# A hybrid decoder step on one NeuronCore: all filler products of ones by ones on TensorE are taken out

## The chip, the core and the metric

One NeuronCore of a Trainium2 chip runs the whole program. The metric is device time in microseconds, the median of several runs. TensorE's clock is granted at one of two levels, 1.2 GHz or 2.4 GHz; the profile shows it as a share, 0.50 or 1.00, and as a mean where a stretch holds both. In this text "cold" is the lower level and "warm" the upper one.

## The reference, cut to what matters

The program computes one inference step of a decoder with two layers, for 528 prompt tokens (16 of them learned) and 8 running sequences of one token each. The work that matters here:

```python
def layer(x, p, mixer):
    x = post_norm(x, 0.5 * swiglu(x, p['ffn1_up'], p['ffn1_down']), p['ln_g'][0], p['ln_b'][0])
    parts = split_in(x @ p['w_in'] + p['b_in'])
    y, state = mixer(parts, p)          # mLSTM branch and latent attention branch, merged
    x = post_norm(x, y, p['ln_g'][1], p['ln_b'][1])
    x = post_norm(x, 0.5 * swiglu(x, p['ffn2_up'], p['ffn2_down']), p['ln_g'][2], p['ln_b'][2])
```

The mLSTM branch of the prompt is a recurrence over chunks of tokens, four heads at once; that of the 8 samples is one step per sequence on its own matrix state. The attention branch is causal attention over the 528 tokens (8 heads), and for the samples attention over 4096 cached positions each. No result of a filler product is read by anything.

## The kernel before, in words

Each engine has a program of its own, written out by hand in order; engines meet only through semaphores. TensorE's program is the block from L637 on. A float32 weight product is made of three products of rounded parts (high by high, high by low, low by high), all issued by `product` (L636 in the profile): these are the feed-forward layers, the input projections, the merge and the output projection. SyncE streams the weights into four slots, ScalarE (L1171) and VectorE (L1502) split them into parts.

A layer runs in this order on TensorE:

- `ffn`, 11 double tiles up and 8 tiles down, then `norm`: ones-by-data products for the mean (L671) and the variance (L676). What follows `norm` needs the normalised rows `x_hi`, `x_lo`, which VectorE (L1550, L1554) and ScalarE (L1202) make in eight pieces; the next `product` waits for them piece by piece.
- the input projections, then `mlstm`: transposes (L726, L732), and the loop over NCH = 6 chunks of 88 tokens. `chunk_in(c)` makes the decay rows (L742, L744, L745), the query-key products (L748), the transposed keys (L750) and the broadcast weights (L755). ScalarE copies those (L1285), VectorE makes `q_w` and `q_wn` (L1651, L1652). The body then makes the sums (L770), the new state (L772), and the outputs (L774, L777, L778). `chunk_in(c + 1)` stands in the program right behind chunk c's last product L778.
- still in `mlstm`, the 8 samples: per sample b the products L799 and L800 (8 rows by 512 columns) broadcast the value, VectorE updates the sample's state with three operations (L1674, L1676, L1678), and for sample b - 1 eight products of one column (L805) read the new state. Then per head the normalisation: means L814, variances L821.
- `mla_prompt`: root-mean-square sums L830, the rotation of the shared key L834, its transposes L717 and L718 (`turn_kv`), then four head pairs. A pair is weight products (L636), rotation L863, and attention in 12 blocks: scores L895, L892 and L893 with the mask product L897, maximum on VectorE (L1747), exponential on ScalarE (L1367), transposes of the probabilities L908, products with the values L917. L929 transposes the values.
- `mla_samples`: transposes L953 of a weight, which ScalarE copies (L1382), products L959, the loop over cached pages (L971, L986, L989, L1007), and the join of the partial results (from L1052), which waits for weights from VectorE (L1825) before L1066.
- merge, output projection, `norm`, the second `ffn` and `norm`. After the second layer the result is transposed out (L1150).

The change concerns `keep_warm` (L658 to L664) and its calls. `keep_warm(bank, count)` issues `count` products of a 128x128 block of ones (read as bfloat16) by 256 columns of ones, into a PSUM bank that holds nothing at that moment. The products carry no semaphore wait and no increment. They stand in TensorE's program, so what follows them is issued behind them. Its calls, with the count of products:

| place | products per call | calls per layer |
|---|---|---|
| `norm`, after the variance sums | 20 | 3 |
| `chunk_in`, between L750 and L755 | 5 | 6 |
| `mlstm`, after the first `chunk_in` | 24 | 1 |
| `mlstm`, after L778, ahead of `chunk_in(c + 1)` | 5 | 5 |
| samples, between L800 and L805 | 12 | 8 |
| after L834 | 20 | 1 |
| head pair, after the first score | 4 | 4 |
| head pair, after the second score | 12 | 4 |
| after L953 | 22 | 1 |
| join, after L1061 | 30 | 1 |

Together that is 371 per layer, 742 in all.

Of the kernel before, what the change touches and what calls it, by code (L numbers as in the profile page):

```python
# [27 lines left out]
BF16 = mybir.dt.bfloat16  # L28
# [5 lines left out]
P = 128  # L34
# [73 lines left out]
def hybrid_decoder_program(nc, A, O):  # L108
    ctx = ExitStack()
    with ctx:  # L110
# [30 lines left out]
        ones = place("ones", [P, P], F32)  # L141
# [162 lines left out]
        ps = ctx.enter_context(nc.psum_tensor("ps", [P, 8, 512], F32))  # L304
# [315 lines left out]
        def _(pe):  # L620
# [34 lines left out]
                ins.then_inc(x_turned, 1)  # L655
            pe.wait_ge(const_loaded, 16 * 5)

            def keep_warm(bank, count, first=0, cols=256):  # L658

                warm = ones[:, :].bitcast(BF16)
                for _ in range(count):
                    mm(ps[:, bank, first:first + cols], warm[:, 0:P], warm[:, 0:cols], start=True, stop=True, skip_group_check=True)  # L664

            def norm(l, k):

                pe.wait_ge(summed, l * 6 + 2 * k + 2)
                for part in range(2):
                    for half in range(2):  # L670
                        ins = mm(ps[:, 4 + half, 0:HT], ones[:, :], tmp[:, part, half * HT:(half + 1) * HT], start=part == 0, stop=part == 1)  # L671
                ins.then_inc(mean_done, 1)
                for nt in range(KT):
                    pe.wait_ge(squared, l * 24 + 8 * k + nt + 1)
                    for half in range(2):
                        ins = mm(ps[:, 6 + half, 0:HT], ones[:, :], sq_t[:, nt, half * HT:(half + 1) * HT], start=nt == 0, stop=nt == KT - 1)  # L676
                ins.then_inc(var_acc, 1)
                keep_warm(0, 20)

            def ffn(l, f, k_up, k_dn, x_needed):  # L680
                with pe.Fori(0, FT // 2) as i:
# [38 lines left out]
            def mlstm(l):  # L720
# [17 lines left out]
                def chunk_in(c):  # L738

                    sl = slice(c * CH, (c + 1) * CH)  # L740

                    mm(ps[0:CH, 0, 0:HA * CH], row_a[:, sl], ident[0:HA, 0:HA].unsqueeze(2).to_broadcast([HA, HA, CH]), start=True, stop=False)  # L742
                    for h in range(HA):
                        mm(ps[0:CH, 0, h * CH:(h + 1) * CH], ident[0:HA, h:h + 1].to_broadcast([HA, CH]), row_p[:, sl], start=False, stop=False)  # L744
                    mm(ps[0:CH, 0, 0:HA * CH], ident_b[:, :], mask_b[:, :].unsqueeze(1).to_broadcast([CH, HA, CH]), start=False, stop=True).then_inc(ch_in, 1)  # L745

                    for h in range(HA):
                        mm(ps[0:CH, 1, h * CH:(h + 1) * CH], qk[:, HA + h, sl], qk[:, h, sl], start=True, stop=True)  # L748
                    for h in range(HA):
                        ins = turn(ps[0:CH, 6, h * P:(h + 1) * P], qk[:, HA + h, sl], ident[:, :])  # L750
                    ins.then_inc(ch_in, 1)
                    keep_warm(2, 5)

                    for h in range(HA):
                        ins = mm(ps[:, 2 + h // 2, (h % 2) * 2 * CH:(h % 2 + 1) * 2 * CH], ident[0:HA, h:h + 1].to_broadcast([HA, P]), row_we[:, :, sl], start=True, stop=True)  # L755
                    ins.then_inc(ch_in, 1)
# [3 lines left out]
                    return ps[:, 7, h * (DK + 2):(h + 1) * (DK + 2)] if h < HA - 1 else ps[:, 4, HA * CH:HA * CH + DK + 2]  # L760

                chunk_in(0)
                keep_warm(5, 24)
                for c in range(NCH):


# [10 lines left out]
                        mm(ps[:, 4, h * CH:(h + 1) * CH], c_st[:, h, 0:DK], q_w[:, h, :], start=False, stop=True, skip_group_check=True)  # L777
                    mm(ps[:, 5, 0:HA * CH], ones[:, :], q_wn[:, :, :], start=False, stop=True, skip_group_check=True).then_inc(ch_out, 1)  # L778
                    if c + 1 < NCH:
                        keep_warm(0, 5)  # L780
                        chunk_in(c + 1)

                pe.wait_ge(ch_done, l * NCH + NCH)
# [10 lines left out]
                for b in range(DEC + 1):  # L794
                    if b < DEC:
                        if b >= 2:
                            pe.wait_ge(c_new, l * DEC + b - 1)
                        row_b = ident_r[:, b:b + 1].to_broadcast([DEC, P])
                        mm(ps[:, 5 + b % 2, :], row_b, v_hi[:, :, :], start=True, stop=False)  # L799
                        mm(ps[:, 5 + b % 2, :], row_b, v_lo[:, :, :], start=False, stop=True).then_inc(c_vb, 1)  # L800
                        keep_warm(1, 12, 256)
                    if b:
                        pe.wait_ge(c_new, l * DEC + b)
                        for h in range(HA):
                            ins = mm(ps[:, 7, h * DEC + b - 1:h * DEC + b], c_smp[:, (b - 1) % 4, h, :], qk[:, h, NP_TOK + b - 1:NP_TOK + b], start=True, stop=True)  # L805
                        ins.then_inc(c_read, 1)
# [17 lines left out]
            def mla_prompt(l):  # L824
# [8 lines left out]
                for half in range(2):  # L833
                    ins = mm(ps[0:QK_DIM, 4 + half, 0:HT], rot_m[:, :], misc[:, half * HT:(half + 1) * HT], start=True, stop=True)  # L834
                ins.then_inc(kr_rot, 1)
                keep_warm(6, 20)
                pe.wait_ge(rms_norm, l * 5 + 5)
                pe.wait_ge(kr_done, l + 1)
                for c in range(NCH + 1):
# [14 lines left out]
                def head_pair(i, first):  # L854
# [67 lines left out]
                    pe.wait_ge(q_roped, l * 8 + i * 2 + 1)  # L922
                    pe.wait_ge(qkv_read, l * 16 + i * 4 + 3)
                    score(0)
                    keep_warm(7, 4)

                    pe.wait_ge(qkv_read, l * 16 + i * 4 + 4)
                    for c in range(NCH):
                        ins = turn(ps[0:CH, 6 + c // 4, (c % 4) * P:(c % 4 + 1) * P], v_p[:, c * CH:(c + 1) * CH], ident[:, :])  # L929
                    ins.then_inc(v_turned, 1)  # L930
                    score(1)
                    keep_warm(4, 12)
                    for n in range(N):
                        turn_probs(n)
                        if n + 2 < N:
# [10 lines left out]
            def mla_samples(l):  # L946
# [5 lines left out]
                    for r in range(2):  # L952
                        ins = turn(ps[0:NOPE, h // 2, (h % 2) * KV_RANK + r * P:(h % 2) * KV_RANK + (r + 1) * P], uk[:, r, h * NOPE:(h + 1) * NOPE], ident[:, :])  # L953
                ins.then_inc(uk_turned, 1)
                keep_warm(6, 22)
                pe.wait_ge(uk_read, l + 1)
                for r in range(2):
                    for h in range(HB):
# [100 lines left out]
                pe.wait_ge(j_sread, l + 1)  # L1059
                pe.sem_inc(waited, 1)  # L1060
                turn(ps[0:DEC, 1, 2 * P:2 * P + 32], j_sn[:, :], ident[0:32, 0:32]).then_inc(j_turned, 1)  # L1061
                keep_warm(4, 30)
                pe.wait_ge(j_weights, l + 1)
                pe.sem_inc(waited, 1)
                for part in range(2):
# [865 lines left out]
```

## Time and profile before

| | |
|---|---|
| median of 3 runs | 3398.93 us (3389.02 to 3408.89) |
| profiled execution, its own time | 3408.58 us |
| its span from first to last instruction | 3406.4 us |
| mean granted clock of TensorE | 0.964 |
| TensorE busy, matmuls | 3222.7 us (95%), 27800 instructions |
| TensorE busy, weight loads | 3014.7 us (89%) |
| VectorE, ScalarE, GpSimd busy | 1360.0, 1061.2, 133.6 us |
| mean DMA rate | 87 GB/s |

Times in the rows are microseconds from the start of the span, durations too; "x8" is a count of merged instructions, and the duration then reaches from the first start to the last end. A float32 product appears as two records. The bracket at the end of a row says how long the engine stood idle before it and what released it.

### The profile page before, as it was taken

Reading aid. Unit: us, or ns where it says so; the run is one execution under the profiler, and the core shown is the slowest. Engines: PE = TensorE matmul, PEld = TensorE weight load, DVE = VectorE, ACT = ScalarE, POOL = GpSimd, SP = SyncE. Lnnn points to the kernel's source line nnn. Section 1 sums busy time; section 2 is a strip of 40 time slices with the busy share of each in tenths; the row PEclk is TensorE's granted clock in tenths of the full one; section 3 lists DMA queues with packets and bytes.
Section 4 is the critical chain, followed back from the end, with each engine's and each line's share of the span. In section 5 each row is a group of like instructions: output and inputs, shape, how many; then the busy total and the mean of one; then the engine's idle time right before and its main releaser. Section 6 shows DMA issues by size and latency. Waiting matters only on the chain.

```text
span 3406.4 us, 68469 instructions
## 1 busy us (share of the span) xinstructions
PE 3222.7 (95%) x27800; PEld 3014.7 (89%) x27800; DVE 1360.0 (40%) x1874; ACT 1061.2 (31%) x1555; POOL 133.6 (4%) x168
## 2 busy tenths in 40 slices
PE   8999999989998999999999999999899999899997
PEld 7999989767777998999999999987677789899996
DVE  3333345366333454333333334444653334533334
ACT  3222134134343323222232222331534433222213
POOL 0000000000330000000000000000013200000000
PEclk9999999689998999999999999997999989999999
DMA  5332321021561332232232222301125423232321
GB/s 133 90 89 79 84 72 47 1 62 36 207 237 49 89 93 68 86 88 85 63 101 86 85 85 63 94 23 45 22 100 221 162 74 96 63 88 87 89 86 55
DMA packets 443324, 296.49 MB, mean 87 GB/s; under 512 B 24327, under 2 KB 430571, under 8 KB 434985
## 3 DMA queue, kind: packets, MB, share of 16 engines
q1 hardware_dynamic: 430265, 217.05, 22.7%
q0 software_dynamic: 12928, 77.64, 6.1%
q8 instruction: 89, 1.46, 0.2%
q14 instruction: 42, 0.34, 0.0%
HBM read 286.44 MB, written 8.34 MB: 87 GB/s over the span
## 4 chain that ended last, share of the span: by engine, by line
PE 88%; DVE 5%; ACT 4%; issue 2%; DMA 0%; ACTq 0%; SPq 0%; DVEq 0%
PE ps L636 66%; PE ps L971 3%; PE ps L986 2%; PE ps L664 2%; PE ps L1007 2%; PE ps L676 1%; PE ps L917 1%; DVE x_lo L1554 1%; PE ps L989 1%; PE ps L908 1%; PE ps L755 1%; PE ps L895 1%; ACT prob L1367 1%; DVE att_nm L1747 1%; PE ps L1023 1%
## 5 line engine op out<-in xcount | busy, mean ns | idle before, releaser
L1502 DVE TENSOR_TENSOR w_lo<-w_raw,w_hi 128x1024 fp32r<-128x1024 f32 x436 | 533.5, 1225 | 1032.4 <-ACT w_hi L1171 1027.8
L636 PE MATMUL ps<-x_hi,w_hi 128*128 128x268 f32 x4032 | 839.7, 290 | 26.1 <-DVE x_lo L1554 17.7
L1171 ACT ACTIVATE w_hi<-w_raw 128x1024 fp32r<-128x1024 f32 x436 | 460.8, 1058 | 1188.6 <-PE ps L636 1175.8
L636 PE MATMUL ps<-x_lo,w_hi 128*128 128x268 f32 x4032 | 830.4, 287 | 0.0
L636 PE MATMUL ps<-x_hi,w_lo 128*128 128x268 f32 x4032 | 829.0, 287 | 0.0
L636 PEld LDWEIGHTS ps<-x_hi,w_hi 128*128 128x128 f32 x4032 | 632.1, 189 | 34.1 <-DVE x_lo L1554 24.7
L636 PEld LDWEIGHTS ps<-x_lo,w_hi 128*128 128x128 f32 x4032 | 634.6, 190 | 0.0
L636 PEld LDWEIGHTS ps<-x_hi,w_lo 128*128 128x128 f32 x4032 | 631.5, 189 | 0.0
L636 PE MATMUL ps<-h_hi,w_hi 128*128 128x268 f32 x1408 | 289.9, 288 | 5.0 <-issue 2.8
L636 PE MATMUL ps<-h_hi,w_lo 128*128 128x268 f32 x1408 | 290.8, 288 | 0.0
L636 PE MATMUL ps<-h_lo,w_hi 128*128 128x268 f32 x1408 | 289.4, 287 | 0.0
L636 PEld LDWEIGHTS ps<-h_hi,w_hi 128*128 128x128 f32 x1408 | 221.3, 189 | 5.6 <-issue 5.6
L636 PEld LDWEIGHTS ps<-h_hi,w_lo 128*128 128x128 f32 x1408 | 221.1, 190 | 0.0
L636 PEld LDWEIGHTS ps<-h_lo,w_hi 128*128 128x128 f32 x1408 | 220.8, 189 | 0.0
L1211 ACT ACTIVATE tmp<-ps 128x536 f32<-128x536 f32 x88 | 54.4, 618 | 376.5 <-PE ps L636 376.5
L1563 DVE TENSOR_TENSOR tmp<-tmp,ps 128x536 f32<-128x536 f32 x88 | 62.7, 713 | 255.3 <-PE ps L636 255.3
L1799 DVE COPY ckv_t<-ps 128x512 f32<-128x512 f32 x128 | 88.5, 692 | 176.5 <-PE ps L971 176.5
L664 PE MATMUL ps<-ones 128*128 128x256 bf16 x742 | 104.7, 296 | 0.0
L664 PEld LDWEIGHTS ps<-ones 128*128 128x128 bf16 x742 | 75.7, 105 | 25.8 <-issue 11.4
L986 PE MATMUL ps<-ckv_t,q_cur 128*32 128x128 f32 x2048 | 82.7, 279 | 11.8 <-ACT ckv_t L1396 6.6
L1396 ACT ACTIVATE ckv_t<-ps 128x512 f32<-128x512 f32 x128 | 73.1, 599 | 58.1 <-PE ps L971 58.1
L986 PEld LDWEIGHTS ps<-ckv_t,q_cur 128*32 128x32 f32 x2048 | 49.2, 109 | 37.8 <-issue 29.5
(369 smaller groups left out, 3667.5 us busy)
## 6 DMA issues: line engine op xcount, KB each, us to landing
w_raw<-in_ffn_up SPq DMA_DIRECT2D x180, 512.0 KB, 3.8
w_raw<-in_w_in SPq DMA_DIRECT2D x72, 512.0 KB, 3.9
w_raw<-in_ffn_down SPq DMA_DIRECT2D x64, 512.0 KB, 3.8
w_raw<-in_ffn_down SPq DMA_DIRECT2D x32, 384.0 KB, 3.3
w_raw<-in_w_o SPq DMA_DIRECT2D x16, 512.0 KB, 3.8
c_smp<-in_state_C SPq DMA_DIRECT2D x16, 256.0 KB, 3.0
out_new_C_sample<-c_smp SPq DMA_DIRECT2D x16, 256.0 KB, 2.4
w_raw<-in_w_pa SPq DMA_DIRECT2D x16, 256.0 KB, 2.8
```

Of the source, the lines that this page charges most:

```text
L636: ins = mm(ps[0:m, 2 * p + half, 0:HT], w[:, s, off + t_ * m:off + t_ * m + m], x[part][:, k0 + t_, half * HT:(half + 1) * HT], start=firs ...
L664: mm(ps[:, bank, first:first + cols], warm[:, 0:P], warm[:, 0:cols], start=True, stop=True, skip_group_check=True)
L676: ins = mm(ps[:, 6 + half, 0:HT], ones[:, :], sq_t[:, nt, half * HT:(half + 1) * HT], start=nt == 0, stop=nt == KT - 1)
L971: ins = turn(ps[:, 2 * (q % 2) + r, j * P:(j + 1) * P], page_buffer(b)[0][:, o:o + P], ident[:, :])
L986: mm(ps[32 * j:32 * j + 32, 6, q * P:(q + 1) * P], q_cur[:, r, :], ckv_t[:, q % 2, r, j * P:(j + 1) * P], start=r == 0, stop=False, skip_g ...
L1007: ins = mm(ps[32 * j:32 * j + 32, 5, 0:KV_RANK], p_t[:, q, 32 * j:32 * j + 32], page_buffer(b)[0][:, o:o + KV_RANK], start=q == 0, stop=q ...
L1171: f(w_hi[:, s, :], w_raw[:, s, :], ACT.Copy).then_inc(hi_made, 1)
L1211: f(two(tmp[:, j, :]), pair(2 * j), ACT.Silu).then_inc(silu_done, 1)
L1396: f(ckv_t[:, q % 2, 0, :], ps[:, 2 * (q % 2), :], ACT.Copy).then_inc(pg_read_l, 1)
L1502: v.tensor_tensor(w_lo[:, s, :], w_raw[:, s, :], w_hi[:, s, :].bitcast(F32), ALU.subtract).then_inc(lo_made, 1)
L1563: v.tensor_tensor(two(tmp[:, j, :]), two(tmp[:, j, :]), pair(2 * j + 1), ALU.mult).then_inc(prod_done, 1)
L1799: v.tensor_copy(ckv_t[:, q % 2, 1, :], ps[:, 2 * (q % 2) + 1, :]).then_inc(pg_read_v, 1)
```

## The change

The definition of `keep_warm` and all ten calls are deleted. Nothing else is touched: order, waits, buffers and the other engines' programs stay.

```diff
-            def keep_warm(bank, count, first=0, cols=256):
-                warm = ones[:, :].bitcast(BF16)
-                for _ in range(count):
-                    mm(ps[:, bank, first:first + cols], warm[:, 0:P], warm[:, 0:cols], start=True, stop=True, skip_group_check=True)
             def norm(l, k):
...
                 ins.then_inc(var_acc, 1)
-                keep_warm(0, 20)
...
                     ins.then_inc(ch_in, 1)
-                    keep_warm(2, 5)
...
                 chunk_in(0)
-                keep_warm(5, 24)
...
                     if c + 1 < NCH:
-                        keep_warm(0, 5)
                         chunk_in(c + 1)
...
                         mm(ps[:, 5 + b % 2, :], row_b, v_lo[:, :, :], start=False, stop=True).then_inc(c_vb, 1)
-                        keep_warm(1, 12, 256)
...
                 ins.then_inc(kr_rot, 1)
-                keep_warm(6, 20)
...
                     score(0)
-                    keep_warm(7, 4)
...
                     score(1)
-                    keep_warm(4, 12)
...
                 ins.then_inc(uk_turned, 1)
-                keep_warm(6, 22)
...
                 turn(ps[0:DEC, 1, 2 * P:2 * P + 32], j_sn[:, :], ident[0:32, 0:32]).then_inc(j_turned, 1)
-                keep_warm(4, 30)
```

## Rows read from the trace of the kernel before

**Rows 1.** The chain of waits: share of the span by line.
```profile
by line: PE ps L636 66.4%; PE ps L971 2.8%; PE ps L986 2.3%; issue 2.1%; PE ps L664 1.7%; PE ps L1007 1.6%; PE ps L676 1.3%; PE ps L917 1.1%; DVE x_lo L1554 0.9%; PE ps L989 0.8%; PE ps L908 0.7%; PE ps L755 0.6%; PE ps L895 0.6%; ACT prob 
```
**Rows 2.** Stretches: length, busy time per engine, granted clock, DMA; the six chunks.
```profile
586.00:589.00 3.00, 0.00 (x0) 0.00 (x0) 0.00 (x0) 3.00 (x7) 0.00 (x0) 1.00 0.00 0
589.00:675.50 86.50, 86.08 (x433) 68.23 (x433) 25.84 (x51) 15.12 (x28) 0.00 (x0) 0.66 0.00 1
2270.00:2342.00 72.00, 71.50 (x433) 57.78 (x433) 25.84 (x52) 15.18 (x28) 0.00 (x0) 0.81 0.00 1
630.00:661.00 31.00, 31.00 (x127) 25.21 (x126) 7.23 (x15) 4.49 (x8) 0.00 (x0) 0.50 0.00 1
```
**Rows 3.** Timeline of one chunk that ran wholly cold, layer 0.
```profile
644.36 1.45 PE L778 MATMUL ps<-q_wn,ones 128*128 128x352 f32 x2
...
645.60 1.27 PE L664 MATMUL ps<-ones 128*128 128x256 bf16 x5
...
646.81 1.47 PE L742 MATMUL ps<-ident,row_a 4*88 4x352 f32 x2
...
661.98 1.45 PE L778 MATMUL ps<-q_wn,ones 128*128 128x352 f32 x2
```
**Rows 4.** Timeline of one chunk that ran wholly warm, layer 1.
```profile
2302.95 0.71 PE L664 MATMUL ps<-ones 128*128 128x256 bf16 x5
2303.58 0.82 PE L742 MATMUL ps<-ident,row_a 4*88 4x352 f32 x2
...
2312.52 0.71 PE L664 MATMUL ps<-ones 128*128 128x256 bf16 x5
```
**Rows 5.** Timeline of one sample's step while cold, layer 1.
```profile
2354.75 0.79 PE L799 MATMUL ps<-v_hi,ident_r 8*128 8x512 f32 x1
...
2355.90 2.74 PE L664 MATMUL ps<-ones 128*128 128x256 bf16 x12
...
2358.43 1.71 PE L805 MATMUL ps<-qk,c_smp 128*128 128x1 f32 x8
2360.06 0.79 PE L799 MATMUL ps<-v_hi,ident_r 8*128 8x512 f32 x1
```
**Rows 6.** Timeline, first and last step of the eight samples, both layers.
```profile
684.53 0.79 PE L799 MATMUL ps<-v_hi,ident_r 8*128 8x512 f32 x1
...
707.49 1.84 PE L805 MATMUL ps<-qk,c_smp 128*128 128x1 f32 x16
...
2350.93 0.79 PE L799 MATMUL ps<-v_hi,ident_r 8*128 8x512 f32 x1
...
2378.29 1.84 PE L805 MATMUL ps<-qk,c_smp 128*128 128x1 f32 x16
```
**Rows 7.** Stretches from the samples' end to L830, layers 0 and 1.
```profile
709.70:725.00 15.30, 8.14 (x32) 5.68 (x32) 11.08 (x16) 11.87 (x20) 0.00 (x0) 0.92 0.33 61
2380.50:2397.30 16.80, 9.66 (x32) 6.95 (x32) 11.09 (x16) 11.85 (x20) 0.00 (x0) 0.83 0.32 55
```
**Rows 8.** Timeline, transposes of the shared key: a warm and a cold group.
```profile
738.93 0.42 PE L717 MATMUL ps<-ident,ckv 128*88 128x128 f32 x2
...
740.12 0.66 PE L717 MATMUL ps<-ident,ckv 128*88 128x128 f32 x2
```
**Rows 9.** Timeline after the weight transposes L953, layer 0.
```profile
879.95 1.87 ACT L1382 ACTIVATE uk_t<-ps 64x2048 f32<-64x2048 f32 x1 [4.28 <-PE ps L953]
...
882.25 3.73 PE L959 MATMUL ps<-q_smp,uk_t 64*128 64x8 f32 x32
```
**Rows 10.** Timeline and a stretch of the attention part of a head pair, layer 0.
```profile
788.53 1.47 PE L664 MATMUL ps<-ones 128*128 128x256 bf16 x12
...
790.26 0.40 ACT L1367 ACTIVATE prob<-ps,att_nm 88x176 f32<-88x176 f32 x1
...
755.00:775.00 20.00, 18.13 (x166) 14.30 (x163) 14.48 (x27) 10.51 (x17) 0.00 (x0) 1.00 0.12 30
```
**Rows 11.** Stretch behind the first `norm` of layer 0, wholly cold.
```profile
442.70:446.00 3.30, 3.30 (x15) 3.22 (x15) 3.30 (x6) 1.56 (x3) 0.00 (x0) 0.50 0.00 0
```
**Rows 12.** Stretch of the join between its fillers and L1066, layer 0.
```profile
1059.50:1062.60 3.10, 0.16 (x2) 0.00 (x0) 2.93 (x9) 0.87 (x1) 0.00 (x0) 1.00 0.37 89
```

## The prediction

> **What bounds the kernel now.** I read the chain of waits first. It is TensorE's: the weight products of L636 are 66.4% of the span, and the fillers L664 themselves are 1.7% of it, some 58 us [rows 1]. So the fillers are not only in idle time; a part of them is paid for. The question is then what they buy. A filler's result is read by nothing, so the one thing it can buy is TensorE's clock. Hence I read stretches with their granted clock, and look for two levels of one and the same work. The reader should see this in the six chunks of the mLSTM loop: both layers do the same 433 records, but layer 0 needs 86.5 us at a mean clock of 0.66 and layer 1 72.0 us at 0.81 [rows 2]. Just ahead of the loop TensorE does nothing at all for 3.0 us [rows 2]; that is where the clock falls. It is thus the clock, level by level, that sets the price of each place, and I go through the places by it.
>
> The sum is made against the profiled execution, 3408.6 us by its own time (span 3406.4). That stands 9.7 us above the median of the runs shown, 3398.9. The runs differ by 20 us, and the two layers above differ by 14.5 us in one stage with equal work, so I take this spread for luck with the clock in the chunks. The kernel after has little of that luck left (next part), so I do not subtract the 9.7.
>
> **Chunks: +23.9 us.** One cold chunk lasts from 644.36 to 661.98, 17.62 us [rows 3]. Its first filler group holds the next product back from 645.60 to 646.81, 1.21 us [rows 3]; there are two groups per chunk, so without them a cold chunk is 17.62 - 2.42 = 15.2 us. That it is TensorE's own time shows in the 31 us in which it was busy for 31.0 us at 0.50 [rows 2]: no wait is there to take the fillers' place. A warm chunk lasts 9.57 us, its group 0.63, so without fillers 8.3 us [rows 4]. Which of the two will it be? In those 31 us the fillers were all issued, TensorE had no gap, and the clock still stayed down [rows 2]. With the fillers gone the same products remain and nothing else, so I see nothing that could lift it, and the idle stretch ahead of the loop lowers it in either layer. I take all 12 chunks as cold: 6 x 15.2 = 91.2 us per layer, against 86.5 and 72.0: +4.7 and +19.2. The first chunk has 24 more fillers; its 15.2 holds without them, since the waits of its chain are then shorter than the cold products. The bounds are 15.2 and 8.3 us per chunk; 15.2 is nearest to the long cold row.
>
> **Samples: -5.2 us.** Per sample the cold step lasts 2354.75 to 2360.06, 5.31 us, and the fillers hold L805 back from 2355.90 to 2358.43, 2.53 us [rows 5]. Without them it is 2.8 to 3.0 us, as the first weight load of L805 no longer hides behind a filler; I take 2.9. Products of 8 rows and of one column are left, so I take this stage as cold throughout. Eight steps and the first 1.15 us (2354.75 to 2355.90) make 24.4 us. Before: 684.53 to 709.33 (707.49 + 1.84), 24.8 us, and 2350.93 to 2380.13, 29.2 us [rows 6]. So -0.4 and -4.8. What is late next is again L805, then VectorE's three operations; SyncE's state loads come at the same pace as before.
>
> **Head normalisation behind the samples: +3.1 us.** Before, layer 0 came into it warm and needed 15.3 us, layer 1 came into it part cold and needed 16.8 [rows 7]: 1.5 us dearer at a clock of 0.83 against 0.92, that is some 3.2 us more of cold. Both will come into it cold. Its dense ones-products lift the clock after some microseconds; with 5 us cold, +2.3 in layer 0 and +0.8 in layer 1. Bounds: 0 and +3 each.
>
> **Shared key: +2.6 us.** Between L834 and the transposes TensorE will idle for the VectorE chain, which covers the 20 fillers. The clock then falls earlier, and the transposes L717 run at 0.66 a group instead of 0.42 [rows 8]: seven groups by 0.24 at most 1.7 us, some of them cold before already; with a slightly later rise in the first weight products 1.3 per layer. Bounds 0.3 and 2.5.
>
> **Weight transposes and L959: +5.4 us.** ScalarE's copy ends at 881.82 and L959 began at 882.25, behind the fillers [rows 9]: -0.4. But L959 is 32 products of 8 columns, 3.73 us warm. No row shows it cold; the nearest are the one-column products L805, 8 in 1.71 us cold and 16 in 1.84 warm [rows 5, 6], a factor of 1.86. All cold that is +3.2; I take two thirds, +2.2, and +0.9 for the first page transposes, which start cold for longer. So +2.7 per layer, bounds -0.4 and +4.
>
> **Head pairs: +4 us.** The group of 12 stands between the second score and the first L908. It seems to be on the chain, but the next step waits for ScalarE's second exponential (790.26 to 790.66) [rows 10], whose start hangs on VectorE and ScalarE alone: the gain is 0 to 0.3 us per pair. The cost hangs on the clock. The attention has 14.3 us of weight loads in 20 us, warm throughout, and fillers only in its first microseconds [rows 10]. If it fell there and stayed down, 14.3 x 1.86 = 26.6, +6.6 us a pair. Bounds 0 and 8 x 6.6 = 53; the rest of the part holds its clock without fillers, so I stay near the low end: one short fall in a layer, 2 us each.
>
> **Norms and join: 0.** Behind `norm` I expect the clock to fall each time, since TensorE will idle there as it does ahead of the chunks [rows 2]. But the products then wait for pieces of `x_hi` and `x_lo`: in a cold stretch of 3.3 us VectorE was busy for all 3.3 [rows 11], so it sets the pace at either level. That is the cover; were it gone, half of the cold time would be lost. Five such places count (the last `norm` is followed by transposes that were cold anyway). At the join the 30 fillers end long before L1066, and in the 3.1 us between them TensorE did 0.16 us of work while VectorE made the weights [rows 12]: 0 to +1 us.
>
> The Trainium skill, "TensorE: Matmul & The Clock Gate", section Terms, prices a cold clock as the throttled time by the share of pulses lost, here half, wherever it falls. By it the five norms would cost some 2.4 us each, and the sum would be 3454; rows 11 speak against it there.
>
> **Sum.** 23.9 - 5.2 + 3.1 + 2.6 + 5.4 + 4.0 = +33.8 us; 3408.6 + 33.8 = 3442.4 us. That is 1.3% over the median before.
>
> **The rivals.** (A) *Faster.* The clock stays where it was and only the fillers' time on the chain goes: 1.7% of the span, 58 us [rows 1], less what VectorE's waits take back, gives about 3360. For it: the chain does name L664. Against: the clock fell even with fillers in place [rows 2, 3]. It decides in the chunks: the average chunk must be under 13 us for the 12 to be no dearer than before. Chance 0.04. (B) *No change.* The chunks still get warm now and then: with half of them at 8.3 us the 12 cost 141 us in place of 158.5, -17.5, and with the other terms, +9.9, the result is 3401. For it: both layers had warm chunks. Against: only with fillers. 0.08. (C) *Slower still.* The attention goes cold for good in six of eight pairs, 6 x 6.6 = 40 in place of 4: 3478. For it: the fillers stand at its thinnest place. Against: its clock of 1.00 through the rest. 0.06. (D) The five norms pay: cold for 3.3 to 6.6 us each and TensorE, not VectorE, the bound, +12: 3454. For it: at the end of the eight pieces TensorE takes over. Against: rows 11. 0.10. The rule of the Trainium skill named above is this case.
>
> **How the numbers follow.** The forecast has 0.72, rivals 0.04, 0.08, 0.06 and 0.10. Its own range, with the bounds of the small terms and of the first chunk's clock, is 3424 to 3460. The range for 8 in 10 takes in D and a part of the way to C: 3420 to 3468; A, B and C lie outside, 0.18. Half a per cent, 17 us, is about what a measurement of this kernel can tell from no change: below 3382 lies A, 0.04; between 3382 and 3416 lies B, 0.08; above lies the rest, 0.88.
>
> **What would show it.** In the changed kernel: a granted clock of 0.50 from the first chunk to the head normalisation in both layers, 15.2 us between two L778, 2.9 us between two L799, L959 over 5 us, attention at 1.00 nearly throughout, and the eight pieces behind `norm` as long as before. A mean clock of about 0.94 goes with it, from 0.964. The prediction is wrong if chunks of 8 to 9 us appear, or if the time between L908 rows of a pair stretches to half as much again.

## The result, and the profile after

The kernel after took 3457.19 us (median of 4 runs, 3451.34 to 3463.28), the kernel before in the same session 3399.51 us: ratio 1.0156, 95% interval 1.012 to 1.0192. The profiled execution took 3451.86 us, its span is 3450.2 us, and the mean granted clock is 0.932, from 0.964. All removed lines shift the numbering: L755 is now L745, L778 is L767, L799 and L800 are L787 and L788, L805 is L792, L895 is L881, L959 is L942.

The chain of waits, by line, of the kernel after. The fillers are gone from it, and what had cold clocks before shows instead: the broadcast weights L745, the samples' products L792, the chunk's L761 to L766.

```profile
PE ps L636 66%; PE ps L954 3%; PE ps L969 2%; PE ps L990 2%; PE ps L903 1%; PE ps L668 1%; DVE x_lo L1536 1%; PE ps L745 1%; PE ps L972 1%; PE ps L792 1%; PE ps L894 1%; PE ps L881 1%; PE ps L761 1%; PE ps L766 1%; PE ps L763 1%
```

Stretches of the kernel after, columns as in [rows 2] (named in the first line): the chunks up to the samples in both layers, a part of them, the eight samples, the head normalisation, and the cold stretch in a head pair.

```profile
core 0: us, PE busy (x) PEld busy (x) DVE busy (x) ACT busy (x) POOL busy (x), PEclk, DMA share, GB/s
589.00:691.00 102.00, 97.71 (x375) 78.69 (x375) 29.50 (x61) 17.09 (x34) 0.00 (x0) 0.50 0.00 1
2281.00:2382.60 101.60, 97.34 (x375) 78.50 (x375) 29.46 (x61) 17.09 (x34) 0.00 (x0) 0.50 0.00 1
642.00:673.00 31.00, 31.00 (x120) 24.86 (x119) 9.00 (x18) 5.53 (x10) 0.00 (x0) 0.50 0.00 1
691.00:715.40 24.40, 23.35 (x81) 18.29 (x80) 16.55 (x26) 0.42 (x2) 0.00 (x0) 0.50 0.51 142
715.40:733.50 18.10, 10.96 (x32) 7.89 (x32) 11.08 (x16) 11.88 (x20) 0.00 (x0) 0.78 0.25 50
2407.00:2424.20 17.20, 10.02 (x33) 7.16 (x33) 11.08 (x16) 11.93 (x20) 0.00 (x0) 0.80 0.32 54
2493.00:2523.70 30.70, 30.70 (x164) 25.63 (x163) 14.67 (x25) 7.30 (x12) 0.00 (x0) 0.50 0.15 39
```

The same stage of the kernel before, from the first L742 to the first L799:

```profile
589.15:684.53 95.38, 90.89 (x455) 72.39 (x455) 29.40 (x61) 17.16 (x34) 0.00 (x0) 0.64 0.00 1
2270.04:2350.93 80.89, 76.31 (x455) 61.96 (x455) 29.41 (x61) 17.16 (x34) 0.00 (x0) 0.77 0.00 1
```

VectorE and ScalarE do the same work in the same time. TensorE has 80 records less (79 are the fillers) and yet is busy for longer: that is the clock, 0.50 in every chunk. The last stretch of the kernel after is a surprise of size: of one head pair of eight, in layer 1, the attention is cold from its third block to its end.

Because both programs have the same records apart from the fillers, the start of every product can be set against its counterpart. This table is worked out from those starts (us, layer 0 and layer 1):

| stage | before | after | difference | predicted |
|---|---|---|---|---|
| chunks, first L742 to first L799 | 95.4, 80.9 | 102.0, 101.6 | +6.6, +20.7 | +23.9 |
| samples, to L814 | 25.2, 29.6 | 24.4, 24.4 | -0.9, -5.3 | -5.2 |
| head normalisation, to L830 | 15.3, 16.8 | 18.1, 17.2 | +2.8, +0.4 | +3.1 |
| shared key, to the first L863 | 23.7, 23.8 | 24.9, 25.7 | +1.2, +1.9 | +2.6 |
| head pairs, to L953 | 127.8, 127.8 | 127.5, 139.2 | -0.3, +11.4 | +4.0 |
| weight transposes and L959, to the 41st L971 | 19.7, 19.8 | 22.5, 22.6 | +2.8, +2.8 | +5.4 |
| pages and join, to the merge | 179.5, 179.7 | 179.7, 179.5 | +0.2, -0.1 | 0 |
| merge to the next chunks, or to L1150 | | | -1.3, -1.2 | 0 |
| last transposes L1150 | 10.7 | 13.2 | +2.5 | 0 |

With -0.1 ahead of the first chunk the differences make +44.1 us up to TensorE's last record, against +33.8 predicted; the spans differ by 43.8 us.

The timeline of one chunk of the kernel after, to set against [rows 3], then the fall of the clock in the head pair. The columns are start, duration, engine, line and operands.

```profile
665.10 1.45 PE L767 MATMUL ps<-q_wn,ones 128*128 128x352 f32 x2
680.59 1.45 PE L767 MATMUL ps<-q_wn,ones 128*128 128x352 f32 x2
...
2325.73 1.45 PE L767 MATMUL ps<-q_wn,ones 128*128 128x352 f32 x2
2327.11 1.47 PE L733 MATMUL ps<-ident,row_a 4*88 4x352 f32 x2
...
2457.53 0.28 PE L894 MATMUL ps<-ident,prob 88*88 88x88 f32 x1 [0.77 <-ACT prob L1349]
...
2458.77 0.35 PE L894 MATMUL ps<-ident,prob 88*88 88x88 f32 x2 [0.47 <-ACT prob L1349]
...
2460.00 0.91 PE L881 MATMUL ps<-k_c,q_c 96*88 96x440 f32 x2
...
2474.93 0.63 PE L894 MATMUL ps<-ident,prob 88*88 88x88 f32 x6 [0.19 <-ACT prob L1349]
...
2490.64 0.28 PE L894 MATMUL ps<-ident,prob 88*88 88x88 f32 x1 [0.78 <-ACT prob L1349]
...
2491.88 0.35 PE L894 MATMUL ps<-ident,prob 88*88 88x88 f32 x2 [0.47 <-ACT prob L1349]
...
2493.15 1.67 PE L881 MATMUL ps<-k_c,q_c 96*88 96x440 f32 x2
...
2516.61 1.09 PE L894 MATMUL ps<-ident,prob 88*88 88x88 f32 x6
```

From L767 to L767 a cold chunk takes 15.49 us. From L767 to the first product of the next chunk it is 1.38 us, where before it was 1.24 us to the filler [rows 3]. In the head pair the score product of 440 columns takes 0.91 us in the pair before and 1.67 us in the cold one. What stood ahead of the fall are the waits of the pair's first blocks for ScalarE's probabilities (0.78 and 0.47 us), the place where the fillers stood. The pair before has the same waits (0.77 and 0.47 us) and kept its clock, so the waits alone do not decide it. TensorE was then busy for all of 30.7 us at 0.50, and only the next pair's weight products brought the clock back.

### The profile page after: what moved, and what is told of

Same layout as the page of the kernel before. It is cut to its first block, busy times and chain, and to the rows that moved or that the text cites. A ratio compares the mean times of both kernels' runs of the same rounds, so it can differ in the third digit from the quotient of the medians.

```text
span 3450.2 us, 66985 instructions
## 1 busy us (share of the span) xinstructions
PE 3232.4 (94%) x27058; PEld 3023.0 (88%) x27058; DVE 1360.5 (39%) x1874; ACT 1061.4 (31%) x1555; POOL 133.6 (4%) x168
## 3 DMA queue, kind: packets, MB, share of 16 engines
q8 instruction: 84, 1.38, 0.2%
## 4 chain that ended last, share of the span: by engine, by line
PE 89%; DVE 5%; ACT 3%; issue 2%; DMA 0%; ACTq 0%; SPq 0%; DVEq 0%
PE ps L636 66%; PE ps L954 3%; PE ps L969 2%; PE ps L990 2%; PE ps L903 1%; PE ps L668 1%; DVE x_lo L1536 1%; PE ps L745 1%; PE ps L972 1%; PE ps L792 1%; PE ps L894 1%; PE ps L881 1%; PE ps L761 1%; PE ps L766 1%; PE ps L763 1%
## 5 line engine op out<-in xcount | busy, mean ns | idle before, releaser
L636 PE MATMUL ps<-x_hi,w_hi 128*128 128x268 f32 x4032 | 842.7, 291 | 31.9 <-DVE x_lo L1536 23.7
L1509 DVE SCALAR_TENSOR_TENSOR res<-ps,res 128x536 f32 x48 | 34.4, 716 | 107.4 <-PE ps L636 107.4
L903 PE MATMUL ps<-v_c,prob_t 88*88 88x66 f32 x672 | 75.6, 258 | 0.2
```

What stands on the lines that cost most here:

```text
L636: ins = mm(ps[0:m, 2 * p + half, 0:HT], w[:, s, off + t_ * m:off + t_ * m + m], x[part][:, k0 + t_, half * HT:(half + 1) * HT], start=firs ...
L903: ins = mm(ps[0:CH, 6 + hh, q * (DV + 2):(q + 1) * (DV + 2)], prob_t[:, n % 2, kt, :], v_c[:, kt, hh, :], start=kt == 0, stop=kt == q)
```

## The experiments

Times of different sessions differ a little in the kernel before (3399.5 to 3409.4 us), so each run is set against the kernel before of its own session, or by stages. The ratios with their 95% intervals are those on record; they differ a little from the quotient of the two medians.

**1. The chunks' fillers alone put back into the kernel after** (with the definition of `keep_warm`, here and in experiment 2).

```diff
                     ins.then_inc(ch_in, 1)
+                    keep_warm(2, 5)
...
                 chunk_in(0)
+                keep_warm(5, 24)
...
                     if c + 1 < NCH:
+                        keep_warm(0, 5)
                         chunk_in(c + 1)
```

> The kernel after, with only the fillers of the chunks put back (5, 24 and 5: 79 per layer). Theory (the chunks' fillers buy the clock there, and the chunks are the largest part of the loss): the two chunk stages, 102.0 and 101.6 us without fillers against 95.4 and 80.9 before in the two profiled executions, come back to some 80 to 97 us each, with chunks of 9 to 10 us among them, and the time falls from 3457 to about 3421 us (3412 to 3432); the rest of the loss stays. Rival (the fillers were only time on the path, and the clock in the chunks goes its own way): every chunk stays at 0.50 and pays 2.4 us for its two groups, 3457 + 29 = about 3486 us.

Measured: 3432.28 us (12 runs, 3392.97 to 3450.48; ratio to the kernel before 1.0048, 1.0019 to 1.0076, where the kernel after has 1.012 to 1.0192). By the medians that is 25 us less than the kernel after, at the edge of the theory. Its two chunk stages and a head pair:

```profile
589.67:671.11 81.44, 76.76 (x454) 61.43 (x455) 29.41 (x61) 17.18 (x34) 0.00 (x0) 0.77 0.00 1
2272.21:2367.59 95.38, 90.88 (x454) 72.36 (x454) 29.42 (x61) 17.17 (x34) 0.00 (x0) 0.64 0.00 1
780.90:811.60 30.70, 30.70 (x164) 25.62 (x163) 14.76 (x25) 7.40 (x12) 0.00 (x0) 0.50 0.16 40
```

The stages are those of the kernel before to 0.6 us, with the layers exchanged: which layer is the luckier is chance. The rival's 3486 us is out. Two head pairs were cold here, one per layer, 11.6 us each. Nine of the runs lie between 3392.97 and 3436.17 us; these 43 us say how much is left to chance, in the chunks and in the pairs.

**2. The head pairs' fillers alone put back.**

```diff
                     score(0)
+                    keep_warm(7, 4)
...
                     score(1)
+                    keep_warm(4, 12)
```

> The kernel after, with only the fillers of the head pairs put back (4 and 12: 64 per layer). Theory (without them the clock falls at the start of a pair in one or two of the eight, and then stays down for the whole attention part, 43.4 us in place of 33.1): no pair longer than 34 us, no stretch at 0.50 inside the attention, and the time falls by one or two times 10.3 us, from 3457 to 3437 to 3447 us. Rival (the cold pair has nothing to do with the fillers, its clock falls by chance): one pair of 43 us in some executions as before, 3457 us or a little above.

Measured: 3444.59 us (5 runs, 3443.07 to 3449.59; ratio to the kernel before 1.0106, 1.0081 to 1.0132). By the medians that is 12.6 us less than the kernel after, but the two intervals overlap, so the stages have to show it. All four pairs of layer 1, then the stretch of them that lies where the kernel after is cold, 43.0 us behind the first rotation:

```profile
2451.29:2579.59 128.30, 118.18 (x1014) 98.27 (x1013) 80.57 (x153) 52.44 (x87) 7.75 (x8) 0.99 0.20 63
2494.30:2525.00 30.70, 28.46 (x249) 24.07 (x248) 19.76 (x36) 12.35 (x21) 0.00 (x0) 1.00 0.15 39
```

128.3 us against 139.2 after and 127.8 before; no pair is cold. The kernel after lost a pair in one layer and not in the other, so chance is the rival here, and the traces answer it. In the three layers with a cold pair (layer 1 of the kernel after, both of experiment 1) the clock had risen to 1.00 1.2 to 1.3 us ahead of the first rotation L863, and it fell in the second pair, 43.0 to 43.1 us behind that rotation; in layer 0 of the kernel after, which lost none, it had risen 2.8 us ahead. With the fillers back it rose 1.2 us ahead in both layers, as in those that fell, and stayed up. In all twelve traces with these fillers the four pairs of a layer take 127.8 to 128.3 us. The fillers' own cost is the difference to layer 0 of the kernel after, 127.5 us: 64 fillers per layer cost 0.3 to 0.8 us and save some 11 us for each pair that would have gone cold.

**3. The samples' fillers alone taken out of the kernel before.**

```diff
-                        keep_warm(1, 12, 256)
```

> The kernel before, without the 12 fillers in each of the eight samples' steps, all others kept. Theory (they stand ahead of the products of one column and are paid on the path, 2.5 us each while cold, and what they buy there is worth less): the eight steps take about 24 us in either layer, down from 24.8 and 29.2, the head normalisation behind them takes up to 3 us more in a layer, and the time is 3393 to 3400 us, from 3399.5. Rival (the stage needs the clock that they hold): steps of 2.9 us or more and a cold head normalisation cost more than the fillers did, 3403 us or more.

Measured: 3400.34 us against 3407.93 us (ratio 0.9963, 0.9944 to 0.9981): faster by 7.6 us. Samples and head normalisation, layer 1:

```profile
2347.63:2372.00 24.37, 23.28 (x81) 18.29 (x81) 16.56 (x26) 0.35 (x2) 0.00 (x0) 0.50 0.51 143
2372.00:2390.09 18.09, 10.95 (x33) 7.87 (x33) 11.08 (x16) 11.92 (x20) 0.00 (x0) 0.78 0.26 50
```

The stage is cold from end to end and still 24.4 us; the head normalisation pays for it, 18.1 us in place of 16.8. By stages the two profiled executions differ here by only 2.3 us over both layers (samples -6.1, head normalisation +3.8); another 5.9 us lie in layer 0's chunks (89.5 for 95.4 us), ahead of the first sample, so they are not the samples' fillers, and how the 7.6 us of the medians divide is not shown. Over the traces of all kernels, samples and head normalisation together take 40.5 to 40.9 us in six layers with these fillers and 46.2 to 46.6 us in the other six, and 41.2 to 42.5 us in every layer without them. So the fillers were a gamble that lost on average, by some 2 us a layer (estimated from these lengths), and one of the ten places cost more than it gave.

**4. The chunks' fillers with 8 rows in place of 128.**

```diff
-            def keep_warm(bank, count, first=0, cols=256):
+            def keep_warm(bank, count, first=0, cols=256, rows=P):
...
-                    mm(ps[:, bank, first:first + cols], warm[:, 0:P], warm[:, 0:cols], start=True, stop=True, skip_group_check=True)
+                    mm(ps[:, bank, first:first + cols], warm[0:rows, 0:P], warm[0:rows, 0:cols], start=True, stop=True, skip_group_check=True)
...
-                    keep_warm(2, 5)
+                    keep_warm(2, 5, rows=8)
...
-                keep_warm(5, 24)
+                keep_warm(5, 24, rows=8)
...
-                        keep_warm(0, 5)
+                        keep_warm(0, 5, rows=8)
```

> The kernel before, where the fillers of the chunks (5, 24 and 5) are products of 8 rows of ones in place of 128: as many, as long in columns, at the same places, and TensorE is as busy as before. Theory (what holds the clock up in the chunks is products that fill the rows, and a TensorE that is busy with few rows goes cold): all twelve chunks at 0.50, some 17.6 us each as rows 3 show, the two stages about 115 to 120 us each in place of 95.4 and 80.9, and the time about 3399 + 55 = 3454 us (3445 to 3465). Rival (a TensorE that is busy is enough): chunks as before, and 3399 us within 10.

Measured: 3466.27 us against 3407.93 us (ratio 1.0169, 1.0138 to 1.0199). A stage and 31 us of it, then one filler group in the timeline:

```profile
589.87:706.49 116.62, 112.41 (x454) 88.92 (x454) 29.42 (x61) 17.15 (x34) 0.00 (x0) 0.50 0.00 0
630.00:661.00 31.00, 31.00 (x129) 25.34 (x128) 7.27 (x15) 4.53 (x8) 0.00 (x0) 0.50 0.00 1
```

```profile
645.47 1.24 PE L664 MATMUL ps<-ones 8*128 8x256 bf16 x5
```

As many instructions, as long (1.24 us a group), and TensorE as busy: yet 0.50 through the chunks of both layers (the other stage takes 117.1 us), 58 us slower. In this loop fillers of 128 rows get the clock up in some chunks, and fillers of 8 rows in none, so keeping TensorE busy was not by itself what they did. The Trainium skill, "TensorE: Matmul & The Clock Gate", section Why this matters for your kernels, advises to keep TensorE continuously busy for the highest throughput; this trace, busy 31.00 of 31.00 us at 0.50, shows that here this was not enough.

**5. The norms' fillers taken out of the kernel before.**

```diff
-                keep_warm(0, 20)
```

> The kernel before, without the 20 fillers behind the variance sums of each norm, all others kept. Theory (behind a norm the pieces from VectorE set the pace at either level of the clock): the stretch from the last variance product to the 200th product record behind it is as long as before within 0.3 us in the five inner norms, only the last transposes of the result get up to 2.5 us longer, and the time is that of the kernel before within 4 us. Rival D of the prediction (TensorE is the bound there, and the cold time is paid): about 2.4 us per norm, 12 us more than before.

Measured: 3407.76 us against 3408.17 us, ratio 1.0005 (0.9977 to 1.0033). The 13.85 us behind the first norm, in the kernel before and in this run:

```profile
436.75:450.60 13.85, 10.91 (x66) 9.24 (x65) 11.27 (x16) 7.24 (x10) 0.00 (x0) 0.88 0.00 0
```

```profile
437.40:451.25 13.85, 9.14 (x46) 8.06 (x45) 11.27 (x16) 7.25 (x10) 0.00 (x0) 0.75 0.00 1
```

The clock is lower, and the length to the 200th record is the same: 35.94 and 35.95 us at this norm, within 0.1 us at three other inner norms and at the last. At the first norm of layer 1 it is 35.95 for 34.43 us; this 1.5 us is not the fillers': the kernel after, also without them, has it the other way round at the first norm of layer 0 (34.45 for 35.94), and both lengths also appear in the traces of experiments 6 and 7, which keep them. Rival D is out: its 12 us lie outside the interval, which ends at 11, and four of the five inner norms changed by less than 0.1 us. The 2.5 us that I expected at the last transposes are not there either.

**6 and 7. The burst put into idle time; then also a denser group ahead of the sums.**

```diff
+                pe.wait_ge(turned_read, l * 9 + 2)
+                keep_warm(1, 26)
                 pe.wait_ge(conv_silu, l * 9 + 9)
...
                 chunk_in(0)
-                keep_warm(5, 24)
```

> The kernel before, with the burst of 24 fillers taken from behind the first chunk_in and 26 put into the idle time ahead of it (behind the transposes L732, while ScalarE copies their results). Theory (the idle 3 us ahead of the chunks lower the clock, and a busy TensorE of 128 rows there keeps it): the first chunk runs at 1.00, its 18 us become 9 to 11, and the time is 10 to 20 us below the kernel before; a later chunk can still fall as before. Rival (the first chunk goes cold by its own products and waits, whatever stands ahead of it): the first chunk still at 0.50 with 15 us or more, and a gain of at most 5 us.

Measured: 3407.68 us against 3408.17 us (ratio 1.0009, 0.9977 to 1.0042): nothing. Starts of the first chunks of both layers (L744 is L742 of the kernel before, here and in experiment 8):

```profile
590.42 0.79 PE L744 MATMUL ps<-ident,row_a 4*88 4x352 f32 x2 [0.58 <-ACT conv_out L1280]
599.97 0.82 PE L744 MATMUL ps<-ident,row_a 4*88 4x352 f32 x2
...
2257.95 0.79 PE L744 MATMUL ps<-ident,row_a 4*88 4x352 f32 x2 [0.58 <-ACT conv_out L1280]
2260.97 1.27 PE L664 MATMUL ps<-ones 128*128 128x256 bf16 x5
```

The clock was up after the idle time (L744 takes 0.79 us in both layers, where the first L742 of experiment 10, without a burst, takes 1.44), so the burst kept it, and layer 0's first chunk took 9.55 us. In layer 1 the clock fell 2.2 us into the chunk (the filler group at 2260.97 is cold), and in layer 0 some chunks later. Theory and rival each hold in one layer, and over 12 runs nothing is won; the next edit, on top of this one, went after the fall itself. A second kernel has that edit and no samples' fillers.

```diff
                     ins.then_inc(ch_in, 1)
-                    keep_warm(2, 5)
...
                     pe.wait_ge(ch_own, l * NCH + c + 1)
+                    keep_warm(1, 10)
```

> As burst_ahead, and the five fillers between L750 and L755 replaced by ten between L755 and the sums L770, behind the wait for the state's inputs; the five behind L778 stay. Theory (in a warm chunk the clock falls on the 2.9 us of products of four rows at L755 with little after them, and fillers right behind them hold it): no stretch at 0.50 between the first chunk and the samples, chunks of 9.8 to 10.4 us, each chunk stage about 70 us in place of 95 and 81, and the time 25 to 40 us below the kernel before. Rival (the clock falls elsewhere in the chunk, or does not follow what is put there): chunks of 15 us or more still appear, and the gain is that of burst_ahead or less.

> As chunk_hold, and without the samples' fillers. Theory (they cost 5.7 to 8 us a run in the run without them): a further 4 to 9 us below chunk_hold. Rival (with warm chunks ahead of them the samples start warm, and their fillers would then keep them so at little cost): equal to chunk_hold or up to 5 us slower.

Measured: 3427.24 and 3413.22 us against 3408.17 us (ratios 1.0044, 1.0015 to 1.0073, and 1.0024, 0.9994 to 1.0055). The theory of the first, chunks all warm, failed; its rival, chunks still cold, came true. Three neighbouring stretches of the second of these runs show where the clock falls:

```profile
607.30:610.70 3.40, 3.40 (x29) 2.85 (x28) 0.45 (x1) 0.45 (x1) 0.00 (x0) 1.00 0.00 0
610.70:614.10 3.40, 3.40 (x28) 2.84 (x28) 2.47 (x7) 1.56 (x4) 0.00 (x0) 1.00 0.00 0
614.10:617.50 3.40, 3.40 (x16) 2.46 (x15) 1.58 (x3) 0.76 (x1) 0.00 (x0) 0.50 0.02 5
```

TensorE had no gap at all. In the stretch ahead of the fall it ran the half chunk from the decay rows to L755, which no longer held a filler. My reading of where the loop is thin had been half of it: both halves are thin, one around L755 and one from L742 to L755. Without the samples' fillers the run is 14 us faster than with them, more than expected, with ranges that overlap; the stages of samples and head normalisation differ by 3.3 us in the two profiled executions, and where the rest of the 14 comes from is not shown.

**8 and 9. Groups in both halves of the chunk.**

```diff
+                pe.wait_ge(turned_read, l * 9 + 2)
+                keep_warm(1, 30)
                 pe.wait_ge(conv_silu, l * 9 + 9)
...
+                    keep_warm(2, 4)
                     for h in range(HA):
                         ins = turn(ps[0:CH, 6, h * P:(h + 1) * P], qk[:, HA + h, sl], ident[:, :])
                     ins.then_inc(ch_in, 1)
-                    keep_warm(2, 5)
...
                 chunk_in(0)
-                keep_warm(5, 24)
...
                     pe.wait_ge(ch_own, l * NCH + c + 1)
+                    keep_warm(1, 8)
...
-                        keep_warm(0, 5)
+                        keep_warm(0, 4)
...
-                        keep_warm(1, 12, 256)
```

> The kernel before, without the samples' fillers, with 30 fillers in the idle time ahead of the chunks in place of 24 behind the first chunk_in, and with the chunks' groups spread: 4 between L748 and L750, 8 between L755 and the sums L770 (behind the wait for their inputs), 4 behind L778. Theory (in the two runs with ten fillers ahead of the sums the clock fell in the other half of the chunk, from the decay rows L742 to L755, where only the query-key products and the transposes fill the rows; a chunk needs fillers in both halves): no stretch at 0.50 from the burst to the samples in either layer, chunks of 9.7 to 10.2 us, each chunk stage 66 to 70 us in place of 95.4 and 80.9, and with the samples' 7 us the time 35 to 55 us below the kernel before. Rival (the clock in this loop is not to be held by such a number of fillers): chunks over 15 us appear in both layers, and the time is within 10 us of the kernel before.

> As chunk_even with 6, 10 and 6 fillers in place of 4, 8 and 4. Theory: no stretch at 0.50 either, and each of the twelve chunks 0.6 us longer for six more fillers of 0.107 us, so 6 to 8 us more than chunk_even. If chunk_even's clock still falls in some executions and this one's does not, this one is the faster. Rival: as for chunk_even.

Measured: 3363.68 us (6 runs, 3362.69 to 3364.93) and 3369.6 us, against 3402.23 us: ratios 0.9886 (0.9864 to 0.9908) and 0.9901 (0.9878 to 0.9924). Both stages of the first and its samples, then the starts of two chunks in the timeline:

```profile
589.62:657.17 67.55, 63.33 (x467) 52.95 (x467) 29.41 (x61) 16.65 (x34) 0.00 (x0) 0.95 0.00 1
2244.37:2311.51 67.14, 62.92 (x467) 52.53 (x468) 29.41 (x61) 16.65 (x34) 0.00 (x0) 0.96 0.00 1
657.17:681.54 24.37, 23.29 (x81) 18.28 (x81) 16.56 (x26) 0.36 (x2) 0.00 (x0) 0.50 0.51 142
```

```profile
599.41 0.82 PE L744 MATMUL ps<-ident,row_a 4*88 4x352 f32 x2
609.23 0.82 PE L744 MATMUL ps<-ident,row_a 4*88 4x352 f32 x2
```

A chunk takes 9.82 us, all twelve are warm, and the stages are 28 and 14 us shorter than in the kernel before. Sixteen fillers per chunk in place of ten, but spread, make this the fastest version here, 1.1% faster than the kernel before. That it is the place and not only the number follows from experiment 7: fifteen per chunk in two clusters gave stages of 91.7 and 82.9 us. The spread of the runs goes from tens of microseconds to 2: most of the spread of the kernel before was chance in this loop. Six more fillers per chunk cost 7.8 us in the two stages of the profiled executions, 5.9 us between the medians, and buy nothing.

**10. The spread groups without the burst** (set against experiment 8).

```diff
-                pe.wait_ge(turned_read, l * 9 + 2)
-                keep_warm(1, 30)
```

> chunk_even without its 30 fillers in the idle time ahead of the chunks, the 4, 8 and 4 in every chunk kept. Theory (fillers spread like this hold a clock that is up and only slowly lift one that is down, and the idle 3 us lower it): the first chunk of each layer at 0.50, 17 to 19 us long, the clock back within the first or second chunk, and 10 to 40 us over chunk_even's 3363.7. Rival 1 (the spread groups alone are enough): the first chunk reaches 1.00 within its first 4 us, and at most 4 us are lost. Rival 2 (a cold chunk never lifts itself): all twelve at 0.50 and about 18.9 us, 2 times 6 times 9 = 108 us more.

Measured: 3371.05 us against 3409.35 us (ratio 0.99, 0.9874 to 0.9927). First chunk of layer 0:

```profile
588.77 1.44 PE L742 MATMUL ps<-ident,row_a 4*88 4x352 f32 x2 [3.43 <-ACT conv_out L1278]
594.65 1.47 PE L755 MATMUL ps<-row_we,ident 4*128 4x176 f32 x8
601.33 0.82 PE L742 MATMUL ps<-ident,row_a 4*88 4x352 f32 x2
```

No theory has it whole: the chunk starts cold, is warm from L755 on, lasts 12.56 us, and all others are warm; against experiment 8 the two stages lose 2.8 and 3.0 us. The spread alone holds the clock and also lifts it; the burst is worth these 5.8 us, less than I had expected.

**11. The three small places taken out of the kernel before.**

```diff
                 ins.then_inc(kr_rot, 1)
-                keep_warm(6, 20)
...
                 ins.then_inc(uk_turned, 1)
-                keep_warm(6, 22)
...
-                keep_warm(4, 30)
```

> The kernel before, without the fillers behind L834 (20), behind L953 (22) and in the join (30), all others kept. Theory (the steps of the prediction for these three places): from L830 to the first rotation L863 about 1.3 us longer per layer, from L953 to the 41st product of L971 about 2.7 us longer with L959 at 6.0 us in place of 3.73, the join equal, together some 8 us more than before. Rival (these fillers are in idle time and what follows them is paced by ScalarE and VectorE): the three stretches as before within 0.3 us, and no difference.

Measured: 3422.61 us against 3402.23 us (ratio 1.0061, 1.0037 to 1.0085). Shared key and L953 to the 41st L971, both layers, in this run and then in the kernel before:

```profile
716.91:742.76 25.85, 20.48 (x82) 15.38 (x82) 9.98 (x15) 9.94 (x19) 2.86 (x5) 0.65 0.05 21
2402.84:2427.33 24.49, 19.12 (x82) 14.00 (x83) 9.98 (x15) 9.94 (x19) 2.86 (x5) 0.70 0.08 22
871.00:892.22 21.22, 19.25 (x190) 16.93 (x191) 4.57 (x11) 5.59 (x10) 7.56 (x8) 0.75 0.59 224
2555.14:2578.08 22.94, 20.98 (x190) 18.57 (x191) 4.57 (x11) 5.59 (x10) 7.61 (x8) 0.65 0.53 206
...
725.05:748.73 23.68, 20.50 (x102) 16.01 (x102) 9.98 (x15) 9.92 (x19) 2.86 (x5) 0.76 0.08 23
2397.37:2421.15 23.78, 20.59 (x101) 16.16 (x102) 9.98 (x15) 9.92 (x19) 2.86 (x5) 0.76 0.07 23
876.55:896.28 19.73, 19.73 (x212) 17.16 (x213) 4.57 (x11) 5.49 (x10) 7.56 (x8) 0.84 0.63 241
2548.95:2568.74 19.79, 19.79 (x212) 17.26 (x213) 4.57 (x11) 5.50 (x10) 7.60 (x8) 0.83 0.62 239
```

+2.2 and +0.7, +1.5 and +3.2 us at a lower clock, and VectorE's and ScalarE's columns are those of before within 0.1 us: the rival is out. The pages and the join took 1.7 and 1.9 us more, the last transposes 2.6 us more. By stages the profiled execution (3420.72 us) is 12.1 us over that of the kernel before; the other 8 of the 20 us between the medians come from where the two profiled executions lie among their runs, that of before 6.4 us above its median here, that of this run 1.9 us below. That chance in the chunks puts them there is likely, but not shown.

## Why the prediction was right, and where it was off

The time, 3457.2 us, is within the range and on the side predicted; the mechanism (no work saved, the clock lost) is the one that experiments 1, 2, 4 and 8 show. The time lies 14.8 us above the forecast of 3442.4: some 10 us stand in the stages of the table, 3.4 in the chunks and 7.1 in the head pairs, and the median of the four runs lies 5.3 us above the profiled execution. By its steps:

- **Chunks**: right in kind, all twelve cold. The term was 3.4 us short. A chunk is 15.49 us, not 15.2: I had subtracted the 1.21 us of a filler group twice, and not all of it was the fillers'. Five cold fillers start 0.21 us apart, which makes 1.07 us; the other 0.14 us stood between them and the next product, and by the two timelines the same 0.14 us still stands ahead of L733. I had put the 9.7 us between the profiled execution of before and the median down to luck in the chunks: with these fillers in place the stage takes between 80.9 and 95.4 us in the traces, so there is room for it, but no run shows it for that execution. That the kernel after has little of this luck left holds for its chunks (101.6 to 102.0 us in four stages, with those of experiment 2), not for its head pairs.
- **Samples**: right, 2.93 us a step (predicted 2.9) and -6.2 us. Experiment 3 shows the cold stage by itself, 24.4 us again.
- **Head normalisation, shared key, weight transposes**: +3.2, +3.1 and +5.5 us, against 3.1, 2.6 and 5.4. L959, which no row showed cold, took 6.12 us, inside the bounds that I drew from the one-column products:

```profile
891.20 6.12 PE L942 MATMUL ps<-q_smp,uk_t 64*128 64x8 f32 x32 [1.96 <-ACT uk_t L1364]
```

- **Head pairs**: this is the step that failed. I wrote that the rest of the part holds its clock and took one short fall per layer, 2 us. A fall there is not short: 30.7 us, 11.4 us of time. That is rival C's mechanism in one pair, at nearly twice its price of 6.6 us a pair, which I had worked out for the weight loads of 20 us alone. The attention is 10.2 us longer there by its starts (32.85 us against 22.62), and the next pair's first weight products are cold too. The sign that I had named for a wrong prediction did show in this pair: from the first to the last group of L908 it is 25.97 us against 17.40 in the pair before, half as much again. The 1.00 that I read in [rows 10] was the clock of a part that enters warm; it says nothing of whether it could climb back. The fillers that I took for a saving of 0 to 0.3 us a pair are what keeps it up (experiment 2). That only one pair fell, and the sum stayed inside the range, was luck: in experiment 1 two fell. The four runs lie at 3451 and at 3463 us, and one more cold pair would make that difference; only one execution has a trace, so this is not shown.
- **Norms**: 0 as predicted, by experiment 5. The Trainium skill's rule, the throttled time by the share of pulses lost ("TensorE: Matmul & The Clock Gate", section Terms), does not hold behind a norm: the mean clock fell from 0.88 to 0.75 over 13.85 us and the time stayed. That its 3454 us lies nearer to the 3457 than my sum is chance: the missing time was in the pairs and the chunks.
- **Join and last transposes**: pages and join cost 0 in the kernel after and 1.7 to 1.9 us in experiment 11, both without the join's fillers. Experiment 8, which keeps those, has 181.6 us in layer 1 against 179.7 in layer 0, so these 2 us are not shown to be the fillers'. The last transposes cost 2.5 us after and 2.6 us in experiment 11, where the norm's fillers ahead of them are kept, and nothing in experiment 5, where those are gone. They are long in all four kernels without the three small places and short in all ten with them, although the nearest of these places lies over 600 us ahead; what ties the two together was not settled.
- **Rivals**: A (all fillers are only cost) is true of one place at most, the samples, for some 2 to 8 us. B (half the chunks warm) did not come: none was.

## What to carry to other kernels

Look for one piece of work that appears at two lengths in a trace, read the granted clock of both, and price a filler by what it buys there: here one place cost a little time, one bought nothing, and one was worth tens of microseconds. Where a loop mixes full products with products of a few rows, try the fillers spread, so that no part of the loop is left with thin products alone; here the number counted for less than the place. Sixteen spread fillers per chunk made a stage 67 us that ten clustered ones left at 81 to 95, and fifteen clustered ones at 83 to 92, by chance. And before you say that a part "holds its clock", ask what would bring it back if it fell.

## What was not expected of the hardware

- The clock fell with TensorE busy for 3.40 of 3.40 us, and stayed at 0.50 through 116.62 us of a stage in which TensorE was busy for 112.41 us, with fillers of 8 rows.
- A part of the work can be stable at both levels: the attention of a head pair ran at 1.00 when it came in warm, and at 0.50 for 30.7 us when it had fallen once.
